# The experts' down weights issued from ACT's queue instead of SP's

## The diff under test

The function that issues a down load moves from SP's program to ACT's, with the lookup of the expert's number, the same rule for which loads belong to which block, and the same wait for the down matmuls that free the slot. In ACT's loop the down loads of a block stand behind the Silu of the block and the row copies of the next one. SP keeps the down loads ahead of the stage (experts 0 to 3 and the shared one) and all gate and up loads. The number of loads, their sizes and the rings are as before.

```diff
--- before.py
+++ after.py
@@ -608,15 +608,10 @@
 
                 for b in range(NB):
                     gu_now = [n for n in range(NG, E) if BLOCK_OF[n - NG] == b]
-                    down_now = [n for n in range(PRE, E) if (BLOCK_OF[n - ND] + 1 if n >= ND else 0) == b]
                     if gu_now:
                         sp.wait_ge(gu_full, b + 1)
                     for n in gu_now:
                         load_gu(n, loaded(n))
-                    if b and down_now:
-                        sp.wait_ge(y_full, b)
-                    for n in down_now:
-                        load_down(n, loaded(n))
 
                 sp.wait_ge(most_ready, 1)
                 with sp.If(sp.value_load(most[0:1, 0:1], min_val=0, max_val=TOK + P) > P):
@@ -1685,11 +1680,27 @@
                         act.wait_ge(hid_ready, b)
                     act.activation(sgate, psum[b % 2][:, 0:F], ACT.Silu).then_inc(silu_done, 1)
 
+                dn_v = at_layer("w_expert_down")
+
+                def load_down(n):
+
+                    r = LOADS[n]
+                    e = act.value_load(by_rank[0:1, r:r + 1], min_val=0, max_val=E - 1)
+                    act.dma_start(down[n % ND], dn_v[:, bass.ds(e, 1)].rearrange("a b (p k) n -> p (a b k) n", p=P)
+                                  ).then_inc(down_ready[n % ND], 16)
+
+                act.wait_ge(order_ready, 1)
+                done(act, ("sy", 2, 1))
                 rows_turned(0)
                 for b in range(NB):
+                    down_now = [n for n in range(PRE, E) if (BLOCK_OF[n - ND] + 1 if n >= ND else 0) == b]
                     gated(b)
                     if b + 1 < NB:
                         rows_turned(b + 1)
+                    if b and down_now:
+                        act.wait_ge(y_full, b)
+                    for n in down_now:
+                        load_down(n)
 
                 act.wait_ge(most_ready, 1)
                 with act.If(act.value_load(most[0:1, 0:1], min_val=0, max_val=TOK + P) > P):
```

## The program it belongs to

```python
def expert_block(args):
    tok, e = args
    gu = x[tok] @ w_gu[e]                     # w_gu[e]: 1024 x 512 f32, 2 MB
    return (jax.nn.silu(gu[:, :D_EXPERT]) * gu[:, D_EXPERT:]) @ w_down[e]   # w_down[e]: 256 x 1024 f32, 1 MB

out = lax.map(expert_block, (buf_tok.reshape(n_blocks, MOE_BLOCK), blk_e))
routed = jnp.zeros_like(x).at[buf_tok].add(out.reshape(n_slots, dm) * buf_w[:, None].astype(x.dtype))
```

## Baseline

| | |
|---|---|
| time, median of 3 runs | 2166.53 us (2157.45 to 2167.44) |
| the profiled execution's own time | 2167.15 us |
| its span | 2165.4 us |
| TensorE matmul busy | 1793.3 us (83%) |
| VectorE, ScalarE, GpSimd busy | 573.1, 360.6, 247.5 us |
| DMA traffic | 563.79 MB, mean 260 GB/s |
| SP's queue (q1) | 524.37 MB, 60.8% of 16 engines' span |
| GpSimd's queue (q0) | 37.98 MB, 4.8% |

### Its profile

The page is one execution under the profiler, slowest core; times in us unless marked ns, Lnnn a source line. Parts: engine busy times, 40 slices in busy tenths (PEclk is TensorE's granted clock), DMA queues, the critical chain, the costliest instruction groups (busy, mean ns, idle before and its releaser), DMA issues. The chain is left out here.

```text
span 2165.4 us, 20006 instructions
## 1 busy us (share of the span) xinstructions
PE 1793.3 (83%) x7249; PEld 902.5 (42%) x7249; DVE 573.1 (26%) x1120; ACT 360.6 (17%) x702; POOL 247.5 (11%) x234
## 2 busy tenths in 40 slices
PE   4897799779988889988359969997799888998873
PEld 1685564434333333333117746534343333333321
DVE  1434322531111111111623352245111111111116
ACT  1222341201101111101012223502011110111100
POOL 0000000031111111111100000010411111111111
PEclk8897699599999999999658976996999999999996
DMA  8433324218999999995483342340299999999944
GB/s 306 131 124 139 126 87 152 96 45 337 406 418 412 408 408 402 413 408 226 175 305 101 132 177 98 105 163 30 103 356 420 411 407 413 396 411 404 395 194 176
DMA packets 114074, 563.79 MB, mean 260 GB/s; under 512 B 44616, under 2 KB 46684, under 8 KB 72880
## 3 DMA queue, kind: packets, MB, share of 16 engines
q1 hardware_dynamic: 89648, 524.37, 60.8%
q0 software_dynamic: 24256, 37.98, 4.8%
q10 hardware_dynamic: 64, 0.07, 0.0%
HBM read 560.38 MB, written 48.74 MB: 281 GB/s over the span
## 5 line engine op out<-in xcount | busy, mean ns | idle before, releaser
L978 PE MATMUL bank<-ring,arena_a 128*64 128x512 f32 (+1 forms) x2048 | 606.9, 639 | 109.1 <-DMA ring<-in_w_expert_gu 105.6
L978 PEld LDWEIGHTS bank<-ring,arena_a 128*64 128x64 f32 (+1 forms) x2048 | 219.6, 160 | 441.5 <-issue 437.0
L1003 PE MATMUL bank<-arena_b,arena_a 128*64 128x512 f32 (+1 forms) x704 | 232.4, 597 | 2.7 <-DVE arena_a L1445 2.7
L1436 DVE SCALAR_TENSOR_TENSOR arena_a<-arena_a,slot_w,bank 128x256 f32<-128x256 f32 x80 | 38.4, 480 | 645.6 <-ACT arena_a L1686 645.6
L1759 POOL DMA_INDIRECT scratch_y<-arena_a,slot_idx x80 | 80.9, 1011 | 903.4 <-DVE arena_a L1453 903.4
L1686 ACT ACTIVATE arena_a<-bank 128x256 f32<-128x256 f32 x80 | 30.8, 385 | 915.5 <-PE bank L978 915.5
L1452 DVE COPY arena_a<-bank 128x512 f32<-128x512 f32 x80 | 55.3, 692 | 285.5 <-PE bank L1003 285.5
L757 PE MATMUL bank<-win_hi,xmT_hi 128*128 128x512 f32 (+1 forms) x288 | 110.4, 383 | 9.6 <-DVEq L1131 9.6
L703 PE MATMUL bank<-ring,condT 128*2 128x512 f32 x384 | 65.6, 799 | 63.0 <-DMA ring<-in_w_mod 63.0
L1003 PEld LDWEIGHTS bank<-arena_b,arena_a 128*64 128x64 f32 (+1 forms) x704 | 76.9, 151 | 97.8 <-issue 94.6
L1003 PE MATMUL bank<-arena_a 128*64 128x512 f32 (+1 forms) x320 | 116.4, 597 | 0.0
(11 more groups left out here) (253 smaller groups left out, 1830.7 us busy)
## 6 DMA issues: line engine op xcount, KB each, us to landing
ring<-in_w_expert_gu SPq DMA_DIRECT2D x128, 2048.0 KB, 19.3
arena_b<-in_w_expert_down SPq DMA_DIRECT2D x88, 1024.0 KB, 20.4
ring<-in_w_mod SPq DMA_DIRECT2D x24, 2048.0 KB, 7.6
arena_a<-in_w_expert_down SPq DMA_DIRECT2D x40, 1024.0 KB, 21.6
ring<-in_w_in SPq DMA_DIRECT2D x10, 2048.0 KB, 20.2
ring<-in_w_out SPq DMA_DIRECT2D x4, 2048.0 KB, 8.4
ring<-scratch_y SPq DMA_DIRECT2D x4, 2048.0 KB, 10.7
ring<-scratch_y SPq DMA_DIRECT2D x8, 1024.0 KB, 16.9
```

The costliest lines, as they stand in the source:

```text
L978: ins = pe.matmul(psum[b % 2][w * i:w * i + w, :], xT[:, k, w * i:w * i + w], ring_view(gu_slot(n))[:, k, :], start=(k == 0), stop=(k == K ...
L1003: ins = pe.matmul(psum[5 + f][w * i:w * i + w, :], hT[b % 2][:, k, w * i:w * i + w], down[n % ND][:, k, CH * f:CH * f + CH], start=(k == 0 ...
```

## A guess before measuring

The prediction took the DMA engines, through the bytes of all loads, to bound the expert stages. It summed 2166.5 + 2 x 2.6, less about 2 us for a slightly fuller DMA, to 2169 us, range 2148 to 2192.

## On the chip

Run time went up by 1.2%.

The changed kernel takes 2184.88 us (median of 6 runs, 2175.0 to 2201.52) beside 2164.56 us for the kernel before in the same comparison. The ratio is 1.0117, with a 95% interval of 1.0089 to 1.0145: slower by 1.2%. The two medians by themselves differ by 20.3 us, 0.9%. The profiled execution has a span of 2184.1 us, 18.7 us more than the one before.

What follows compares the result with a forecast made beforehand.

Steps and rivals of the forecast that it cites:

- likeliest case: Whole kernel: time within 0.5% of the kernel before, chance 0.53; the predicted time was 2169 us.
- the bytes of all loads are the limit: Two expert stages: the 16 DMA engines set the pace, share 1.00 and 0.98; the change removes no byte.
- nothing on SP was held up: SP's queue: a pair of down loads costs 1.50 us of issue, but SP's program is idle otherwise.
- ACT should not come late by issuing: ACT's loop: the issue falls into a stretch in which ACT waits 9.89 us for TensorE.
- in the steady stretch two queues only exchange waits: Expert stages before each layer's end: gate and up loads may land 2.6 to 5 us later, but the engines stay full.
- 2.6 us are lost at each layer's end: End of each layer: a gate and up load sharing engines with a 1 MB down load lands about 2.6 us later.
- The 2 us taken off the sum for a slightly fuller DMA: DMA engines: a slightly fuller DMA saves about 2 us of the forecast time.
- the rival on the fast side: DMA engines: two queues reach near 424 GB/s instead of 410, saving about 15 us; faster by over 0.5% had chance 0.2.
- some 800 bound us: Time taken as bound by DMA, of which the fast case would save 3%, cut by what TensorE can't follow.
- Slower by over 0.5%: Whole kernel: chance 0.27, mostly by gate and up loads that share the engines and leave TensorE waiting longer.

## Afterwards

### Why the prediction was right in its range and wrong in its likeliest case

The main cause: with weight loads pending in two hardware queues instead of one, the queue that GpSimd uses for gathers and scatters is served more rarely, and TensorE waits for gathered rows. Its waits before the row transposes are 119.7 us, none of which existed before; its waits for gate and up weights, 105.6 us before, are gone. Both expert stages together grew by 22.8 us, and the kernel went from 2164.56 to 2184.88 us (ratio 1.0117, 1.0089 to 1.0145). With the gathers left out of both kernels the change cost 7.0 us instead of 20.3. With weight packets cut to a mean of 4 KB, both queues kept, the waits for gathered rows disappeared, though waits for weights of 154.8 us came instead and the kernel took 2214.04 us. With all expert loads in one queue again, ACT's, the time was that of the kernel before (ratio 0.9999).

Point by point:

- That the bytes of all loads are the limit, and that nothing on SP was held up: right for the kernel before. Another issuing engine gained nothing: with all expert loads on ACT's queue the kernel took 2162.56 us. In the changed kernel TensorE waits for gathered rows instead of weights.
- That ACT should not come late by issuing: right, shown by that same kernel, where ACT issues the gate and up loads as well.
- That in the steady stretch two queues only exchange waits of TensorE for weights, since the engines stay full, which put the cost there at nothing: this is the step that failed. The two expert stages grew by 22.8 us. The prediction counted two streams in the stage, gate and up and down, and left out the third, the gathers and scatters in GpSimd's queue. It moves 15.4 MB of some 180 between 560 and 1000 us and looked harmless, with 2.4 us of idle time before the transposes. That figure said that the gathers were in time, not by how much. One gather had 15.6 us before it was wanted, and took 24.5 us after the change.
- That 2.6 us are lost at each layer's end, the one cost in the sum: not visible in the changed kernel, where no gate and up load is waited for at all. Where the gathers were left out it was 2.8 us at the end of layer 0, only 1.3 of them waiting, and 0.1 us at the end of layer 1. The 2 us taken off the sum for a slightly fuller DMA have no row behind them, and the engines moved less, not more.
- That two queues may keep the engines fuller, which would give 2150 us, the rival on the fast side: nothing of it showed. The "some 800 bound us" that it works with have no row either. Two stretches of layer 0 moved 403 and 394 GB/s, against 416 and 407 before. With the gathers left out, two queues were no faster than one either, 2106.2 against 2099.21 us.
- Slower by over 0.5% had a chance of 0.27, with the reason that TensorE waits longer for gate and up loads. The direction was among the cases; the reason was not the one, since no gate and up load is waited for in the changed kernel. That the measured 2184.88 us lies inside the range of 2148 to 2192 us is luck: no term of the forecast leads there.

How turns by packet fit the waits: between 560 and 1000 us before, the weight queue carried 164.30 MB in 15011 packets, 10.9 KB each, and GpSimd's queue 15.45 MB in 8993 packets, a mean of 1.7 KB. (A mean only: of all packets in this stretch 6887 are under 512 B, none has 512 B to 2 KB, and 3768 have 2 to 8 KB.) If the engines take one packet of each in turn, GpSimd gets an estimated 1.7 / 12.6, about 14% of the bytes, while both have work. After the change a round is 14.6 + 7.3 + 1.8 KB, and the share is an estimated 7 to 8% while all three have work; with 4 KB packets it is 4.0 + 3.9 + 1.8 KB, and 18%. The queue moved 8.6 to 8.8% of the bytes in all three kernels, so by this estimate only the middle case has a share below what it needs. The scatter's time to landing follows: medians of 10.2, 12.7 and 8.8 us. The page "DMA: Bandwidth & Descriptors" of the Trainium skill, section "Queues, rings and completion order", says that each engine serves the queues that have work in round robin, a whole packet at a time; the traces agree with turns by packet, in these three numbers. Whether what the profile counts as a packet is the page's packet is not shown. The same page, section "Issuing engines are not separate DMA queues", says that issuing from several engines saves only issue time, "which is usually small relative to the DMA itself". Here it did not help, as that says, and the kernel became 1.2% slower (ratio 1.0117) besides.

Why 119.7 us of new waits cost only 22.8: they replaced 105.6 us of old ones. While TensorE waits for rows, the weights catch up. Idle time before the gate and up matmuls and the row transposes went from 111.5 to 125.7 us, 14.2 more. The rest, 8.8 us in the two stages, is busy time, and the clock is the likely cause. Behind some waits TensorE's granted clock is at its lower level, 1.2 GHz. In the changed kernel a gather wait of 3.33 us ended at 998.30 us; in the stretch just behind it the granted clock is 0.51, and 1.00 ahead of it and later. Here us, busy by engine, PEclk, DMA share, GB/s:

```profile
988.00:995.00 7.00, 6.97 (x17) 2.79 (x16) 1.39 (x3) 0.00 (x0) 2.02 (x2) 1.00 1.02 432
999.30:1002.70 3.40, 3.40 (x9) 1.00 (x10) 0.00 (x0) 1.08 (x2) 0.00 (x0) 0.51 1.00 421
1005.00:1012.00 7.00, 7.00 (x33) 2.17 (x32) 1.33 (x3) 0.00 (x0) 1.01 (x1) 1.00 0.82 301
```

The slow stretch now falls on the down matmuls, which follow the transposes: their mean rose from 597 to 657 ns, while that of the gate and up matmuls fell from 639 to 595 ns. The sum of these matmuls' times and the transposes' rose from 1041.3 to 1058.4 us, some of it side by side in pairs, so that it counts more than the engine's 8.8 us. Not every wait is followed by slow matmuls: behind one of 1.75 us that ended at 1013.80 us the eight down matmuls took 3.60 us, as they do without a wait. The mean granted clock of the two stages, 0.95 and 0.95 before and 0.95 and 0.96 after, doesn't show the loss, so that the clock makes all of the 8.8 us is argued and not shown.

That GpSimd's queue lacked throughput, and not only a better place for the gather, is shown by issuing each gather ahead of the scatter in the changed kernel: 2178.47 us, still 106.8 us of gather waits, and 368.6 us in which VectorE waited for scatters.

What stays open: why, without gathers, the change still costs 7.0 us. It all lies in the two expert stages, 4.6 us as longer waits for gate and up weights (67.2 us against 62.6) and 2.3 us as TensorE's busy time, but which loads come late, and where but at the end of layer 0, was not traced. Nor was it traced why the engines' busy share stays at 0.98 to 1.00 while they move less, 3% in the two stretches and 1.7% from 560 to 1000 us (402 against 409 GB/s). By itself 1.7% of the 1073.5 us of both stages is an estimated 18 us, so for part of the loss another reading isn't excluded: that three queues with work make the engines less effective. With the gathers left out no such difference shows (427 and 420 GB/s with the change, 425 and 421 without it), so this reading too needs the gathers. That a queue which waits on its own small packets counts as busy is argued and not shown.

### What to carry to other kernels

Before a stream of large loads gets a second queue, look at who else uses the DMA engines in that stage: a queue of small packets (here gathers and scatters, 1.7 KB in the mean) can lose turns to each further queue of large ones, however few bytes it moves. A wait of nearly zero in the profile is no measure of slack; compare the time from issue to need with the time from issue to landing. Where issue cost must move to another engine, moving the whole stream keeps one queue and was free here.

### What the runs showed of the hardware

Splitting the weights between two queues brought no bandwidth where one already kept the engines at a share of 0.98 to 1.00: 402 GB/s after, 409 before, from 560 to 1000 us. With the weights in 4 KB packets the core moved 387 GB/s in the stretch from 560 to 1000 us, against 402 GB/s with 14.6 and 7.3 KB packets; much of the difference lies in four slices of 11 us with 207 to 278 GB/s and a DMA share of only 5 to 7 tenths, while most others moved 406 to 415. Leaving out 76 gathers, 18.5 MB of 563.8, saved 65 us in the kernel before, while 18.5 MB at the 409 GB/s of its stage would be an estimated 45 us. What the other 20 us are is not shown: the page's count of bytes read from the chip's memory ("HBM read") fell from 560.38 to 520.53 MB, by twice those 18.5, and TensorE's mean granted clock from 560 to 1000 us rose from 0.94 to 0.97 at the same time.
